# The mixing of a hybrid block as four chains in fixed turns, with parameters loaded apart from the weight ring

**Profiler page.** One profiled execution on the slowest core, in us unless ns is written; L12 is line 12 of the kernel. 1 busy time (PEld: TensorE's weight loads), 2 busy tenths in 40 slices (PEclk: granted clock), 3 DMA queues, 4 the chain that ended last, 5 costly groups with the idle time before them and its releaser, 6 DMA issues. The chain is left out here.

```text
span 3965.9 us, 41010 instructions
## 1 busy us (share of the span) xinstructions
PE 3622.4 (91%) x16952; PEld 2764.2 (70%) x16952; DVE 1951.1 (49%) x3024; ACT 1242.0 (31%) x1697; POOL 258.3 (7%) x148
## 2 busy tenths in 40 slices
PE   8999999988999999999999799999979848689996
PEld 6887676765887888876767568877545535568885
DVE  4343236766443453433467755343013453469895
ACT  3222225223321231221242233122023222367773
POOL 1000001000000000000110000000000000122222
PEclk9999999888999999999999889999999659789997
DMA  5442210001222222221100012221211001299994
GB/s 180 143 143 79 85 43 11 1 17 58 89 95 102 96 86 96 95 90 59 54 1 1 22 64 96 106 85 54 95 49 68 0 0 64 90 346 411 406 410 160
DMA packets 65689, 411.92 MB, mean 104 GB/s; under 512 B 6880, under 2 KB 10976, under 8 KB 21856
## 3 DMA queue, kind: packets, MB, share of 16 engines
q1 hardware_dynamic: 63200, 400.92, 27.5%
q0 software_dynamic: 2304, 8.39, 0.6%
HBM read 374.68 MB, written 34.60 MB: 103 GB/s over the span
## 5 line engine op out<-in xcount | busy, mean ns | idle before, releaser
L319 DVE TENSOR_TENSOR w_lo<-ring,w_hi 128x2048 fp32r<-128x2048 f32 x146 | 334.6, 2292 | 876.5 <-ACT w_hi L315 876.5
L315 ACT ACTIVATE w_hi<-ring 128x2048 fp32r<-128x2048 f32 x146 | 280.0, 1919 | 1035.0 <-PE bank L435 600.2
L435 PE MATMUL bank<-x_hi,w_hi 128*128 128x512 f32 x1344 | 529.7, 394 | 13.7 <-DVE xT L493 13.7
L435 PE MATMUL bank<-x_hi,w_lo 128*128 128x512 f32 x1344 | 535.4, 398 | 0.0
L435 PE MATMUL bank<-x_lo,w_hi 128*128 128x512 f32 x1344 | 526.2, 392 | 0.0
L663 PE MATMUL bank<-xn,ring 128*128 128x512 f32 (+1 forms) x784 | 351.5, 605 | 27.5 <-DMA ring<-slots 14.0
L435 PEld LDWEIGHTS bank<-x_hi,w_hi 128*128 128x128 f32 x1344 | 253.6, 189 | 69.4 <-DVE xT L493 14.5
L663 PEld LDWEIGHTS bank<-xn,ring 128*128 128x128 f32 (+1 forms) x784 | 148.8, 193 | 213.9 <-issue 184.2
L435 PEld LDWEIGHTS bank<-x_lo,w_hi 128*128 128x128 f32 x1344 | 253.7, 189 | 62.5
L435 PEld LDWEIGHTS bank<-x_hi,w_lo 128*128 128x128 f32 x1344 | 253.4, 189 | 58.4
L479 PE MATMUL bank<-h_hi,w_hi 128*128 128x512 f32 x704 | 274.0, 389 | 0.0
(11 more groups left out here) (498 smaller groups left out, 5704.4 us busy)
## 6 DMA issues: line engine op xcount, KB each, us to landing
ring<-slots SPq DMA_DIRECT2D x241, 1024.0 KB, 4.9
arena<-slots SPq DMA_DIRECT2D x92, 1024.0 KB, 8.5
x_rows<-v_first SPq DMA_DIRECT2D x23, 512.0 KB, 6.9
xn<-x_rows SPq DMA_DIRECT2D x23, 512.0 KB, 8.2
y_rows<-xn SPq DMA_DIRECT2D x23, 512.0 KB, 8.6
x_aside<-xT SPq DMA_DIRECT2D x2, 2048.0 KB, 6.4
xT<-x_aside SPq DMA_DIRECT2D x2, 2048.0 KB, 8.3
xT<-x_t SPq DMA_DIRECT2D x2, 1024.0 KB, 9.1
```

The costliest lines, as they stand in the source:

```text
L315: e.activation(w_hi[:, k % 2, :], ring[:, k % RING, :], ACT.Copy).then_inc(*act.step(("hi", k)))
L319: e.tensor_tensor(w_lo[:, k % 2, :], ring[:, k % RING, :], w_hi[:, k % 2, :].bitcast(F32), ALU.subtract).then_inc(*dve.step(("slot", k)))
L435: made = e.matmul(bank[b + f][:, :], w.rearrange("p (k n) -> p k n", k=KC)[:, c, f * P:(f + 1) * P], (x_hi, x_lo)[part][:, c, :], start=c ...
```

**Old kernel.**

| | us |
|---|---|
| time, median of 3 runs | 3964.8 (3952.04 to 3970.06) |
| the profiled execution's own time | 3967.74 |
| span of the profiled execution | 3965.9 |
| TensorE busy in the span | 3622.4 (91%) |
| VectorE busy | 1951.1 (49%) |
| ScalarE busy | 1242.0 (31%) |
| GpSimd busy | 258.3 (7%) |

**Task.**

```python
def first_block(x, ...):
    for l in range(DEPTH):
        x = x + 0.5 * swiglu(rms_norm(x, ffn_norm[l, 0]), ...)
        p = rms_norm(x, mix_norm[l]) @ w_in[l]
        pa, pb, pc = split_cols(p, GROUP_SPLITS)
        ya = dsa_attention(pa, ...)                      # indexer, top-k, softmax over the chosen keys
        yb, v_first = rwkv7_time_mix(pb, ...)            # the kernel solves it by tiles, with an inverse each
        yc = gated_deltanet(pc, ...)                     # the same
        x = x + jnp.concatenate([ya, yb, yc], axis=-1) @ w_out[l]
        x = x + 0.5 * swiglu(rms_norm(x, ffn_norm[l, 1]), ...)

def hybrid_mixer(h, w_in, ...):                          # second block
    fq, fk, fv, ff, gq, gk, gv, gg, ga = jnp.split(h @ w_in, offsets, axis=-1)
    fox = forgetting_attention(fq, fk, fv, ff + b_forget)          # 8 heads of 64, causal softmax
    fox = rms_norm_2(fox, fox_out_gain)                            # per head
    log_a = jax.nn.log_sigmoid(ga @ w_alpha_up + b_alpha) / GLA_GATE_TAU
    gla = gla_chunked(gq, gk, gv, log_a)                           # 4 heads, keys 64, values 128
    gla = rms_norm_2(gla, gla_out_gain) * jax.nn.silu(gg)
    return jnp.concatenate([fox, gla], axis=-1) @ w_out

def memory_cross_attention(h, mem_n, ...):
    k, v = mem_n @ w_xk, mem_n @ w_xv                              # mem_n: 256 normed rows
    ...
```

**Change tried.** The mixer of the second block becomes four chains in the turns of a second string: all projections (`p`, through banks 0 and 1, small and gated ones first), attention (`f`), the gated linear part (`g`, in banks 2 and 3) and the memory's norm (`m`). Both norms are made by tiles of 128 tokens within the chains, from one column per head, and the first two weights of the output projection and the rows that need them are split within `f`. Keys and values of the memory are written to their last place at once. The memory's load is issued behind two weight slots instead of before them.

In the layers, ScalarE copies the product of each step of the inverses out of PSUM unmasked, and VectorE adds the result by a masked copy. ScalarE also multiplies the softmax weights by the inverse of their sum. Projections use banks 2 to 4 in place of 5 to 7, and the turned rows of `s` banks 5 to 7 in place of bank 4. The order of turns of the layers is another. The parameters come by a transfer each, straight to their place, and leave the ring.

```diff
 TURNS = (
-    "p r p3 r p r p r2 p r p r4 p r7 p r p r7 p2 r2 p r7 p r p r2 p r3 s r2 p2 r2 s r4 s r d r p r10 "
...
-    "s d s d2 s3 r d s2 r s2 d s3 d s d s3 d s2 d s3 d s2 d s d s3 d s3 d s d s2 r d s2 d s d s d2")
+    "p3 r p2 r2 p r p r p r2 p r7 p r3 p r p r p r6 p r2 p r6 p r p r p r s p r p r8 d r8 s r2 s r4 s "
...
+    "s2 r s d s2 d s3 d s3 d r s2 d s2 d s2 d s d2")
+TURNS_2 = (
+    "p6 g p g p3 g2 p g f g p g p g p g p g2 p2 g f3 g f g f g f m4 g f m2 g m2 f3 g f3 g f3 g f3 g p "
+    "g f9 m p f2 g2 f g f g f p g f3 g f3 g f3 g2 f3 m p m g f3 g f3 p f3 p g f2 p g f m p g f2 p g "
+    "f4 g f2 g f3 g f g f2 p g f3 g f3 g f3 g2 p f3 g2 f g f g f3 g f13 g f2 g f2 p f3 g f g2 f g2 f2 "
+    "g3")
...
-            PAR_AT[l + 1] = FFN_AT[l, 1] + BEFORE_PAR
-            for at, n, who in ((k, FFN_SLOTS, dve), (k + FFN_SLOTS, IN_SLOTS, pe), (k + 46, 4 + BEFORE_PAR, dve),
-                               (PAR_AT[l + 1], 1, pool), (PAR_AT[l + 1] + 1, FFN_SLOTS - BEFORE_PAR, dve)):
+            for at, n, who in ((k, FFN_SLOTS, dve), (k + FFN_SLOTS, IN_SLOTS, pe), (k + 46, 4 + FFN_SLOTS, dve)):
                 slots(at, n, who)
...
         def sync_program(e):
             for k, source in enumerate(sources):
-                if k == IN_AT[2]:
+                if k == 0:
+                    parameters_sync(e, 0)
+                for l in range(DEPTH):
+                    if k == FFN_AT[l, 1] + 3 * FFN_PARTS[0]:
+                        e.wait_ge(*act.at("x_hi", (l, 1), norm_order[l, 1][-1]))
+                        e.wait_ge(*dve.at("x_lo", (l, 1), norm_order[l, 1][-1]))
+                        parameters_sync(e, l + 1)
+                if k == IN_AT[2] + RING:
                     e.wait_ge(*dve.at("normed", "mix2", norm_order["mix2"][-1]))
                     e.dma_start(mem, mem_in).then_inc(mem_landed, 16)
...
-        def parameters_pool(e, n, width):
-            k = PAR_AT[n]
-            e.wait_ge(*there(k))
-            if n:
-                e.wait_ge(*dve.at("x_lo", (n - 1, 1), norm_order[n - 1, 1][-1]))
-            e.tensor_copy(par[:, :width], ring[:, k % RING, :width]).then_inc(*pool.step(("slot", k), ("par", n)))
+        def parameters_sync(e, n):
+            width = NPAR1 if n < DEPTH else NPAR2
+            e.dma_start(par[:, :width], w1_in[two_at + n][:, :width]).then_inc(par_landed, 16)
+
+        def parameters(n):
+            return par_landed, 16 * (n + 1)
...
                     yield
                 for i in range(2):
                     q = 2 * part + i
-                    e.wait_ge(*dve.at("stage", tag, lv, q))
+                    e.wait_ge(*act.at("stage", tag, lv, q))
                     for h in range(4):
                         left, right = R.Tt[:, q, h, :], R.W[i][:, h * P:(h + 1) * P]
                         made = e.matmul(B[i][:, h * P:(h + 1) * P], *((left, right) if lv < 6 else (right, left)),
@@ -816,8 +826,13 @@
 
         def inverse_act(e, tag, R, B, part):
             for lv in range(1, 7):
-                for _ in range(4):
-                    yield
+                for i in range(2):
+                    q = 2 * part + i
+                    e.wait_ge(*pe.at("LT", tag, lv, q))
+                    e.activation(R.W[i], B[i][:, :], ACT.Copy).then_inc(*act.step(("stage", tag, lv, q)))
+                    yield
+                yield
+                yield
...
@@ -827,17 +842,14 @@
 
         def inverse_dve(e, tag, R, B, part):
             for lv in range(1, 7):
+                yield
+                yield
                 for i in range(2):
                     q = 2 * part + i
-                    e.wait_ge(*pe.at("LT", tag, lv, q))
-                    e.tensor_tensor(heads4(R.W[i]), heads4(B[i][:, :]), sweep(C("lev", lv), 4), ALU.mult).then_inc(
-                        *dve.step(("stage", tag, lv, q)))
-                    yield
-                for i in range(2):
-                    q = 2 * part + i
+                    dst, mask = (R.T[:, i], "lev") if lv < 6 else (R.Tt[:, q], "levT")
                     e.wait_ge(*pe.at("TLT", tag, lv, q))
-                    dst = R.T[:, i] if lv < 6 else R.Tt[:, q]
-                    e.tensor_tensor(dst, dst, heads4(B[i][:, :]), ALU.add).then_inc(*dve.step(("T", tag, lv, q)))
+                    e.copy_predicated(dst, sweep(C(mask, lv), 4).bitcast(U32), heads4(B[i][:, :])).then_inc(
+                        *dve.step(("T", tag, lv, q)))
                     yield
...
             def out_of(i):
                 if i >= 3:
                     e.wait_ge(*act.at("in", l, i - 3))
-                return bank[5 + i % 3]
+                return bank[2 + i % 3]
...
-            yield from heads_pe(e, ("q", l), W, R.stat, B, [])
+            yield from heads_pe(e, ("q", l), W, R.stat, B, [act.at("in", l, P_QKVZ + 7)])
...
-            S.attend = softmax_room(("dsa", l), over_tok, bank[5:8], 0)
+            S.attend = softmax_room(("dsa", l), over_tok, bank[5:8], 0, act)
...
@@ -1775,9 +1787,10 @@
                     mx, nm, sm, iv = stats(M, g)
                     p_row = M.p_rows[g % 2][:, :b.width]
                     e.wait_ge(*act.at("exp", tag, g))
-                    e.reciprocal(iv, sm).then_inc(*dve.step())
-                    own(e, dve)
-                    e.tensor_scalar(p_row, p_row, iv, None, ALU.mult).then_inc(*dve.step(("p", tag, g)))
+                    e.reciprocal(iv, sm).then_inc(*dve.step(("inverse", tag, g)))
+                    if M.scaler is dve:
+                        own(e, dve)
+                        e.tensor_scalar(p_row, p_row, iv, None, ALU.mult).then_inc(*dve.step(("p", tag, g)))
...
         def attention_act(e, M, blocks, first, scale):
             tag, n = M.tag, len(blocks)
             for i in range(n + 2):
+                if 1 <= i <= n and M.scaler is act:
+                    g, b = first + i - 1, blocks[i - 1]
+                    p_row = M.p_rows[g % 2][:, :b.width]
+                    e.wait_ge(*dve.at("inverse", tag, g))
+                    e.activation(p_row, p_row, ACT.Copy, scale=stats(M, g)[3]).then_inc(*act.step(("p", tag, g)))
...
                 for g in range(3):
-                    if t or g:
-                        e.wait_ge(*act.at("rotated", l, t if g else t - 1, (g - 1) % 3))
+                    if t:
+                        e.wait_ge(*act.at("rotated", l, t - 1, g))
                     for b in range(4 * g, min(4 * g + 4, 10)):
-                        made = e.transpose(bank[4][:, (b % 4) * P:(b % 4 + 1) * P], S.other[:, b * P:(b + 1) * P],
+                        made = e.transpose(bank[5 + g][:, (b % 4) * P:(b % 4 + 1) * P], S.other[:, b * P:(b + 1) * P],
                                            ident)
...
+        def second_pe(e, F):
+            def out_of(i):
+                if i >= 2:
+                    e.wait_ge(*act.at("in2", i - 2))
+                return bank[i % 2]
+
...
+            by_chunk(e, "mix2", lambda c, n: (w[:, c, 0:48], xn[:, c, :]), [out_of(0)[0:48, :]]).then_inc(
+                *pe.step(("in2", 0), ("slot", k)))
+            yield
+            for first, count, at in ((Q_GLA, 2, 1), (Q_FOX, 4, 3)):
+                for n in range(count):
+                    for c in range(2):
+                        i, k = first + 2 * n + c, IN_AT[2] + at + n
+                        if c == 0:
+                            e.wait_ge(*there(k))
+                        by_channel(e, k, c * P, out_of(i)[:, :], xn).then_inc(
+                            *pe.step(("in2", i), *([("slot", k)] if c else [])))
+                        yield
...
+            e.wait_ge(*dve.at("mem_normed"))
+            for n in range(2):
+                i, k = K_MEM + n, IN_AT[2] + 13 + n
+                e.wait_ge(*there(k))
+                out = out_of(i)
+                for c in range(2):
+                    made = by_channel(e, k, c * P, out[:, MEM * c:MEM * c + MEM], F.mem, n=MEM)
+                made.then_inc(*pe.step(("in2", i), ("slot", k)))
+                yield
...
+        def tile_unit_pe(e, tag, q, wrk, heads, sums, stat, b, free):
+            for wait in free:
+                e.wait_ge(*wait)
+            n = heads // 4
+            e.wait_ge(*act.at("tile_square", tag, q))
+            for c in range(4):
+                made = e.matmul(sums[:, n * c:n * c + n], wrk[:, c * P:(c + 1) * P], bones[:, 0:P:HD] if n == 2 else
+                                ones[:, 0:1], start=True, stop=True)
+            made.then_inc(*pe.step(("tile_sum", tag, q)))
+            yield
+            e.wait_ge(*dve.at("tile_root", tag, q))
+            for c in range(4):
+                if n == 2:
+                    for half in range(2):
+                        made = e.matmul(b[half_of(half), c * P:(c + 1) * P],
+                                        stat[:, 2 * c + half:2 * c + half + 1].to_broadcast([P, HD]), ident, start=True,
+                                        stop=True)
+                else:
```

(233 more changed lines are left out.)

317 lines of the change are left out of this document (117 added, 200 removed), and 12 rows, old and new, of the table TURNS.

**Outcome.** The changed kernel takes 3797.6 us (median of 4 runs, 3773.3 to 3803.6) against 3958.4 us before (median of 4 runs; 3964.8 was that of the first three). The profiled execution is the shortest of the changed kernel's runs, so the two profiled spans lie 194 us apart, some 26 more than the ratio says.

The account below looks back on a forecast made before the run. The prediction took TensorE, by its idle time and slowed clock, to bound the kernel almost throughout. Savings of 113 + 20 + 3 + 20 = 156 us took 3964.8 to about 3810 us, range 3745 to 3885.

Parts of the forecast that it names:

- Second block: Second block's mixing stage: projections spread over other work, norms by tiles, early weights and split output rows save 113 us.
- The first: Second block's mixing stage: two thirds of TensorE's 109.4 us idle time is given back, 73 us.
- The second: Second block's mixing stage: half of the 77 us lost to TensorE's slowed clock is given back, about 40 us.
- Parameters out of the ring: Before feed-forwards' second parts: two 6.9 us residual waits go, with some clock about 20 us; the start gives perhaps 3.
- Layers: Each layer's mixing stage: staging and division on ScalarE and projections in other banks shorten waits, 10 us a layer, 20 in all.
- The strongest way to the other side: Whole kernel: fixed turns, waits for masked copies and ScalarE's extra hop cost some 45 us, 4010 us; chance of slower 0.03.

**Why the prediction was right.**

The forecast was 3810 us, and 3797.6 were measured. The main cause of the gain is the order of the turns in the second block's mixer. With that order put back to nearly what it was, and all else of the change kept, the kernel gained 58 us (39 to 77) in place of 168, and TensorE's idle time in the stage was 79 us instead of 12 (111 before). Made one at a time, the three parts of the change gained 115, 23 and 21 us, 159 together. The 58 us that stay under the old order are the last two and the 14 us by which the rest of this mixer's change shortens its stage.

- **Second block, forecast 113 us: right in the sum, by luck in part.** With this mixer alone changed the kernel gained 115 us (93 to 137). The forecast added two terms. The first, two thirds of TensorE's idle time or 73 us, was too small: 98.6 were measured (111.0 to 12.4), since other chains' work now stands behind nearly every wait; with the old order 79 us stayed idle. The second, 40 us for half of what the slowed clock costs, was too large for what came of it: TensorE's busy time in the stage fell from 448.1 us to 413.6 in the profile of the whole change, but only to 441.4 in that of this mixer changed alone, with the same matmuls. Two things lie in that. Weighting each matmul's time by the clock granted during it, an estimate from the traces, the low clock cost 70 us before and 22 and 52 in these two, so it gave back between 18 and 47, depending on the execution. And the forecast left out that work was added: by the same weighting the matmuls take 379 us at full clock before and 390 and 391 after. Most of this is the norms by tiles, with 160 short matmul records (20.5 us) where 16 long ones did (13.0 us). The two misses have opposite signs and nearly cancelled.
- **Parameters out of the ring, forecast 23 us: right.** The forecast counted two waits of 6.9 us ahead of a feed-forward's second part, some clock behind them, and 3 us at the start. With the parameters alone taken out of the ring the kernel gained 23 us (13 to 32): 9.6 and 9.7 us at the two feed-forwards and 3.6 at the start. Beside each wait, TensorE's busy time fell by 2.7 and 2.8 us (369.2 to 366.5 and 360.9 to 358.1), as the clock of these stages went from 0.99 to 1.00.
- **Layers, forecast 20 us: right in size, thin in mechanism.** The forecast took 10 us a layer for moving the staging of the inverses and the softmax division from VectorE to ScalarE and the projections to other banks; it said nothing of the order of turns. With the layers alone changed the kernel gained 21 us (12 to 29), while idle time fell by 40 us in the two layers and about 9 came back as longer matmuls at a lower clock; in the profile of the whole change none came back. By the profiles, the moves do not carry this by themselves. Under the old turns and banks the layers' two mixers took 1258 us, against 1230 to 1238 with the layers as changed and 1263 to 1271 as before (the runs of the whole kernel, 8 us from the changed one, cannot tell); the new turns and banks with the work back on VectorE took 1302 us, and that kernel lost 61 us. So the size was met in part by luck: the gain needs moves and turns together.
- **The strongest way to the other side, 4010 us, did not come.** It needed the fixed turns to hold engines up, each masked copy to be waited for, and ScalarE's copy to be an extra hop on the path. Idle time fell in every mixer, and two banks instead of four cost 0.8 us of waits. ScalarE's copy of 128x512 from PSUM takes 596 ns where VectorE's masked product took 687 (a plain copy of that size from PSUM takes VectorE 682). That agrees with the Trainium skill, page "Perfetto Trace Analysis", section "Optimizing Scalar/DVE Operations", which gives ScalarE the smaller access overhead on PSUM. VectorE's masked copy takes 727 to 734 ns where its addition took 682 to 686, a little of it back.

**What to carry to other kernels.**

When TensorE idles in one stage and not in the next, look for independent matmuls that run alone ahead of the stage, and deal them out one by one between the steps of the waiting chains; here taking that order back cost 110 us of 168, and the rest of that mixer's change under the old order brought 14 us of the stage. Whether the order does as much by itself was not tried. Count idle time and the clock as two terms: in four profiled executions of the new mixer TensorE idled 12 us each time, while its clock made the stage 426 to 454 us long. Count added matmuls as a third. An instruction moved to another engine and an order of turns belong together: in the layers the new order with the old placement was slower than the old order with it, and the new placement under the old order brought little.

**What the runs showed of the hardware.**

TensorE's clock can stay low although the engine is busy. In the second block's mixer, after a wait of 1.1 us and a run of narrow matmuls (sums of two columns, pairs of 64x128), it fell to half in all four profiled executions of the same matmuls. In three of them it was up again in part after 7 us. With this mixer alone changed it stayed at 0.50 for 60 us with TensorE busy 98% of them; in the changed kernel with the layers' work put back on VectorE it rose, fell again and stayed there for 40 us. The stretches, first of the whole change (its first 7 us and 60 us from about that point on), then of this mixer changed alone, then of the work back on VectorE:

```profile
3010.00:3017.00 7.00, 6.94 (x38) 5.35 (x38) 1.26 (x5) 1.23 (x2) 0.00 (x0) 0.53 0.01 2
...
3010.50:3070.50 60.00, 57.77 (x298) 40.24 (x298) 18.98 (x61) 20.19 (x42) 0.00 (x0) 0.86 0.05 18
```

```profile
3071.00:3131.00 60.00, 58.87 (x176) 33.84 (x175) 14.49 (x47) 15.15 (x31) 0.00 (x0) 0.50 0.00 1
```

```profile
3100.00:3140.00 40.00, 38.93 (x111) 22.09 (x111) 8.63 (x28) 11.03 (x25) 0.00 (x0) 0.50 0.00 0
```

The same products of attention at the two levels, 1.2 GHz with this mixer alone changed and 2.4 GHz with the whole change (start, duration of the pair):

```profile
3078.43 2.07 PE L1753 MATMUL bank<-arena 64*128 64x512 f32 x2
```

```profile
3017.83 1.12 PE L1759 MATMUL bank<-arena 64*128 64x512 f32 x2
```

Followed matmul by matmul, this stretch makes 22 of the 28 us between the two executions of the stage; 5 more arise earlier, at 2942 to 2951 us of the second one, where its clock is 0.50 and that of the first is 1.00. The Trainium skill, page "TensorE: Matmul & The Clock Gate", section "What's actually happening", knows the same two levels and ties the lower one to an idle engine; here the lower one held with TensorE busy 98% of the time, so the measurement goes before the page. Why one execution recovered and the other did not was not tried.
